# Expert weights of a mixture-of-experts layer in 2 MB transfers with 16 KB runs per partition, ring of eight slots

### Which function is being tuned?

```python
def reference(x, c, w_ada, b_ada, ...):
    for l in range(DEPTH):                                     # DEPTH = 1
        mod = jax.nn.silu(c) @ w_ada[l] + b_ada[l]
        shift_m, scale_m, gate_m, shift_f, scale_f, gate_f = [m[:, None, :] for m in jnp.split(mod, 6, axis=-1)]
        h = rmsnorm(x, g_pre_mix[l]) * (1 + scale_m) + shift_m
        y = hybrid_mixer(h, w_in[l], conv_w[l], a_log[l], dt_bias[l], g_dn_out[l],
                         w_br_a[l], w_br_b[l], w_o[l])
        x = x + gate_m * rmsnorm(y, g_post_mix[l])
        h = rmsnorm(x, g_pre_ffn[l]) * (1 + scale_f) + shift_f
        y = routed_moe(h, w_router[l], b_router[l], w_gu[l], b_gu[l], w_down[l], b_down[l])
        x = x + gate_f * rmsnorm(y, g_post_ffn[l])
    return x

def routed_moe(h, w_router, b_router, w_gu, b_gu, w_down, b_down):
    ...
    logits = (x @ w_router).astype(jnp.float32) + b_router.astype(jnp.float32)
    top_val, top_idx = lax.top_k(logits, TOP_K)                # TOP_K = 4 of 32 experts
    top_w = jax.nn.softmax(top_val, axis=-1)
    ...
    def expert_block(args):
        tok, e = args
        gu = x[tok] @ w_gu[e] + b_gu[e]
        gate = jnp.minimum(gu[:, :D_FF], SWIGLU_LIMIT)
        up = jnp.clip(gu[:, D_FF:], -SWIGLU_LIMIT, SWIGLU_LIMIT)
        act = (up + 1) * gate * jax.nn.sigmoid(SWIGLU_ALPHA * gate)
        return act @ w_down[e] + b_down[e]
    ...
```

### What was edited?

The expert weights come in transfers of 2 MB: four for w_gu and two for w_down, into a ring of eight slots of 2 MB, so the capacity stays at 16 MB. Each partition gets one run of 16 KB that is contiguous in memory. For that, partition p holds rows 8p to 8p+7 of a weight matrix in place of rows p, p+128 and so on, and what is multiplied with them is stored in the matching order: the normalized tokens and the router's weights, the activations between w_gu and w_down, and the bias b_gu, which comes in sixteen transfers in place of one. TensorE signals a slot as used after two steps of w_gu or four of w_down. The buffers hT and rows become one buffer and one slot, the two halves of mod another. The mixer's units of 1 MB have their own semaphores (arrived), and their reuse follows from the semaphores of the work itself, without TensorE's waits for its own results (finish_turn is gone). The router's transposes wait for both halves of a token tile, and the transposes of a job for both copies of the result.

```diff
--- before.py
+++ after.py
@@ -37,14 +37,14 @@
 
 BLK = 256
 UNIT = KD * BLK
-GU_UNITS = KD
-DN_UNITS = KF // 2
+GU_UNITS = KD // 2
+DN_UNITS = KF // 4
 UPE = GU_UNITS + DN_UNITS
-RING = 16
+RING = 8
 OUT_BANK = 4
 GROUP = 4
 LAPS = GROUP * UPE // RING
-OWN = 12
+OWN = 6
 MIX_RING = 6
 
 
@@ -111,15 +111,15 @@
         B = [ctx.enter_context(nc.psum_tensor(f"bank{i}", [P, 512], F32)) for i in range(8)]
 
 
-        ring = sb("ring", [P, OWN * UNIT])
+        ring = sb("ring", [P, OWN * 2 * UNIT])
         cst = sb("cst", [P, NCONST])
-        hT = sb("hT", [P, KD * S])
+        hr = sb("hr", [P, KD * S + 2 * D])
+        hT, rows = hr[:, 0:KD * S], hr[:, KD * S:KD * S + 2 * D]
         qkv = sb("qkv", [P, 3 * H * S])
         zT = sb("zT", [P, H * S])
         mbx = sb("mbx", [P, 3 * H * S])
...
@@ -190,6 +190,11 @@
         ffn = gv[1]
         gus = ffn[:, 0:1024]
         ysb = ffn[:, 1024:1536]
+
+        def chunks(n):
+
+            return gus.rearrange("p (f x) -> p x f", f=KF)[:, 64 * n:64 * n + 64, :]
+
         cab = ffn[:, 1536:1536 + NT * P]
...
@@ -256,14 +261,17 @@
 
             return sum(reader(n) == reader(plan[use]) for n in plan[:use + 1])
 
+        def mix_slot(i):
+            return ring[:, i * UNIT:(i + 1) * UNIT]
+
         def slot(i):
             if i < OWN:
-                return ring[:, i * UNIT:(i + 1) * UNIT]
-            return (hT[:, :], rows[:, :], mod[:, D:3 * D], mod[:, 3 * D:5 * D])[i - OWN]
+                return ring[:, i * 2 * UNIT:(i + 1) * 2 * UNIT]
+            return (hr[:, :], mod[:, D:5 * D])[i - OWN]
 
         def landed_count(g):
 
-            return 16 * (g // RING + 1) + (16 * ROUNDS if g % RING < MIX_RING else 0)
+            return 16 * (g // RING + 1)
 
         def unit_source(i):
             kind, c = units[i]
...
 
         def wait_used(engine, i):
 
-            rows_so_far = sum(kind == "row" for kind, _ in units[:i + 1])
-            if units[i][0] == "row":
-                engine.wait_ge(s["row_v"], rows_so_far)
+            kind = units[i][0]
+            if kind == "row":
+                engine.wait_ge(s["row_v"], sum(k == "row" for k, _ in units[:i + 1]))
+            elif kind in ("bra", "brb"):
+                engine.wait_ge(s["ya_ps"], 4 if i < BR0 + 2 else 8)
+            elif kind == "o":
+                engine.wait_ge(s["mix_ps"], i - O0 + 1)
             else:
-                engine.wait_ge(s["unit_used"], i + 1 - rows_so_far)
+                name = max((n for n in UNIT_OF if UNIT_OF[n] <= i), key=UNIT_OF.get)
+                if kind == "ada" and i == UNIT_OF[name]:
+                    engine.wait_ge(s["ada_half"], int(name[-1]) + 1)
+                else:
+                    engine.wait_ge(s["proj"], turns(name))
 
         block = ctx.enter_context(nc.Block())
 
@@ -297,23 +313,22 @@
 
                 u, dst = g % UPE, slot(g % RING)
                 if u < GU_UNITS:
-                    src = A["w_gu"][bass.ds(e, 1), u * P:(u + 1) * P, :].rearrange("e p n -> p (e n)")
+                    src = A["w_gu"][bass.ds(e, 1), :, :].rearrange("e (p d) n -> p (e d n)", p=P)[:, u * 4 * F:(u + 1) * 4 * F]
                 else:
                     v = u - GU_UNITS
-                    src = A["w_down"][bass.ds(e, 1), v * 2 * P:(v + 1) * 2 * P, :].rearrange("e (f p) n -> p (e f) n", p=P)
-                    dst = dst.rearrange("p (f n) -> p f n", f=2)
+                    src = A["w_down"][bass.ds(e, 1), :, :].rearrange("e (p f) n -> p (e f n)", p=P)[:, v * 4 * D:(v + 1) * 4 * D]
                 sp.dma_start(dst, src).then_inc(landed[g % RING], 16)
 
             for i in range(NU):
                 if i == O0:
 
                     sp.wait_ge(s["scratch_dead"], 1)
-                    for g in range(MIX_RING, OWN):
+                    for g in range(MIX_RING // 2, OWN):
                         load(0, g)
                 if i >= MIX_RING:
                     wait_used(sp, i - MIX_RING)
-                v = slot(i % MIX_RING).rearrange("p (k n) -> p k n", k=4 if units[i][0][:2] == "br" else KD)
-                sp.dma_start(v, unit_source(i)).then_inc(landed[i % MIX_RING], 16)
+                v = mix_slot(i % MIX_RING).rearrange("p (k n) -> p k n", k=4 if units[i][0][:2] == "br" else KD)
+                sp.dma_start(v, unit_source(i)).then_inc(arrived[i % MIX_RING], 16)
                 if i == 0:
                     sp.dma_start(wba[:, :].rearrange("p (k n) -> p k n", k=KD),
                                  A["w_in"][:, 2048:2056].rearrange("(k p) n -> p k n", p=P)).then_inc(s["wba_in"], 16)
@@ -331,14 +346,14 @@
                     sp.wait_ge(used[u], jobs)
                     load(e0 + g // UPE, g)
 
-            for g in (*range(MIX_RING), *range(OWN, RING)):
-                if g < MIX_RING:
-                    wait_used(sp, NU - MIX_RING + g)
+            for g in (*range(MIX_RING // 2), *range(OWN, RING)):
+                if g < OWN:
+                    wait_used(sp, NU - MIX_RING + 2 * g)
+                    wait_used(sp, NU - MIX_RING + 2 * g + 1)
                 elif g == OWN:
                     sp.wait_ge(s["lg_ps"], NT)
+                    sp.wait_ge(s["x1"], NT)
                 elif g == OWN + 1:
-                    sp.wait_ge(s["x1"], NT)
-                elif g == OWN + 2:
                     sp.wait_ge(s["h2"], 4)
                 load(g // UPE, g)
             sp.wait_ge(s["tab_v"], 1)
@@ -364,8 +379,7 @@
             for t in range(NT):
                 pool.dma_start(xs[:, t * D:(t + 1) * D], A["x"][t * P:(t + 1) * P, :]).then_inc(s["x2_in"], 16)
             pool.dma_start(rbr, A["b_router"][0:1, :].partition_broadcast(P)).then_inc(s["x2_in"], 16)
-            pool.dma_start(wrt[:, :].rearrange("p (k n) -> p k n", k=KD),
-                           A["w_router"].rearrange("(k p) n -> p k n", p=P)).then_inc(s["x2_in"], 16)
+            pool.dma_start(wrt[:, :], A["w_router"].rearrange("(p k) n -> p (k n)", p=P)).then_inc(s["x2_in"], 16)
             pool.wait_ge(s["ob_a"], H)
             for i, n in enumerate(("g_post_mix", "g_pre_ffn", "g_post_ffn")):
                 pool.dma_start(mbx[:, i * D:(i + 1) * D], A[n][0:1, :].partition_broadcast(P)).then_inc(s["rows_in"], 16)
@@ -373,7 +387,11 @@
             pool.memset(mbx[:, 2 * D:3 * D], 0.0).then_inc(s["zero_b"], 1)
             pool.wait_ge(s["zero_b"], 1)
             pool.dma_start(bdn[0:NE, :], A["b_down"]).then_inc(s["bdn_in"], 16)
-            pool.dma_start(bgu, A["b_gu"]).then_inc(s["bgu_in"], 16)
+            bias_in = A["b_gu"].rearrange("(l f) (v b e) -> v b l f e", f=KF, v=2, e=NE)
+            for b in range(KF):
+                for v in range(2):
+                    pool.dma_start(bgu[16 * b:16 * b + 16, v * KF * NE:(v + 1) * KF * NE].rearrange("l (f e) -> l f e", e=NE),
+                                   bias_in[v, b]).then_inc(s["bgu_in"], 16)
 
 
         @block.scalar
@@ -590,7 +608,7 @@
             act.sem_inc(s["sg_rdy"], 2)
             with act.Fori(0, J) as j:
                 act.wait_ge(used[GU_UNITS - 1], j + 1)
-                act.activation(gus[:, 0:512], B[0][:, :], ACT.Copy).then_inc(s["gu_a"], 1)
+                act.activation(chunks(0), B[0][:, :].rearrange("p (x f) -> p x f", f=KF), ACT.Copy).then_inc(s["gu_a"], 1)
                 act.wait_ge(s["gat"], j + 2)
                 act.activation(xg, B[3][:, :], ACT.Copy).then_inc(s["xg_a"], 1)
...
@@ -973,7 +991,9 @@
                 settle()
                 for q in range(2):
                     a = slice(t * D + q * 512, t * D + (q + 1) * 512)
-                    v.scalar_tensor_tensor(out=gv[0][:, a], in0=gv[1][:, a], scalar=rsc[:, 6 + t:7 + t], in1=SH2[:, q * 512:(q + 1) * 512],
+                    h2_out = gv[0][:, t * D:(t + 1) * D].rearrange("p (k x) -> p x k", k=KD)[:, 64 * q:64 * q + 64, :]
+                    v.scalar_tensor_tensor(out=h2_out, in0=gv[1][:, a].rearrange("p (x k) -> p x k", k=KD), scalar=rsc[:, 6 + t:7 + t],
+                                           in1=SH2[:, q * 512:(q + 1) * 512].rearrange("p (x k) -> p x k", k=KD),
                                            op0=ALU.mult, op1=ALU.add).then_inc(s["h2"], 1)
 
...
+            dve.wait_ge(s["bgu_in"], 256)
...
-                v.tensor_copy(gus[:, 512:1024], B[1][:, :]).then_inc(s["gu_v"], 1)
+                v.tensor_copy(chunks(1), B[1][:, :].rearrange("p (x f) -> p x f", f=KF)).then_inc(s["gu_v"], 1)
...
-                pe.wait_ge(landed[i % MIX_RING], 16 * (i // MIX_RING + 1))
-                return slot(i % MIX_RING).rearrange("p (k n) -> p k n", k=k)
+                pe.wait_ge(arrived[i % MIX_RING], 16 * (i // MIX_RING + 1))
+                return mix_slot(i % MIX_RING).rearrange("p (k n) -> p k n", k=k)
 
...
-
-            def finish_turn(ins, name):
-
-                ins.then_inc(s["proj"], 1)
-                pe.wait_ge(s["proj"], turns(name))
-                pe.sem_inc(s["unit_used"], 1)
...
                     if n == 0:
```

(49 more changed lines are left out.)

### Where does the old version spend its time?

The page is one execution under the profiler, slowest core; times in us unless marked ns, Lnnn a source line. Parts: engine busy times, 40 slices in busy tenths (PEclk is TensorE's granted clock), DMA queues, the critical chain, the costliest instruction groups (busy, mean ns, idle before and its releaser), DMA issues.

```text
span 1353.3 us, 21007 instructions
## 1 busy us (share of the span) xinstructions
PE 1297.8 (96%) x7962; PEld 654.4 (48%) x7963; DVE 425.3 (31%) x1098; ACT 296.7 (22%) x471; POOL 9.3 (1%) x20
## 2 busy tenths in 40 slices
PE   4999999999999999999999999999999999999886
PEld 2788888878833433433433433333343343343332
DVE  1386897332711311221221131131131131131113
ACT  2252002321321221221221122122122122121212
POOL 0010000000000000000000000000000000000000
PEclk9899999999899999999999999999999999999999
DMA  9766488167389999999999999569999999999996
GB/s 312 261 207 201 136 270 275 68 258 266 156 319 417 417 418 418 417 417 418 418 418 418 418 418 417 207 242 419 418 418 395 420 417 417 417 418 418 418 418 251
DMA packets 130701, 468.62 MB, mean 346 GB/s; under 512 B 8800, under 2 KB 61168, under 8 KB 97776
## 3 DMA queue, kind: packets, MB, share of 16 engines
q1 hardware_dynamic: 127408, 460.39, 86.1%
q0 software_dynamic: 1648, 6.60, 1.3%
q10 hardware_dynamic: 1616, 1.23, 0.4%
HBM read 467.13 MB, written 1.05 MB: 346 GB/s over the span
## 4 chain that ended last, share of the span: by engine, by line
PE 71%; SPq 18%; DMA 8%; issue 2%; DVE 2%; ACT 1%; DVEq 0%; ACTq 0%
PE bank L1610 25%; SPq L305 17%; PE bank L1643 13%; PE bank L1193 12%; DMA ring<-in_w_gu 4%; PE bank L1593 4%; PE bank L1578 3%; PE bank L1512 2%; DMA ring<-in_w_ada 2%; DMA mod<-in_w_gu 2%; PE bank L1478 2%; PE bank L1624 2%; PE bank L1375 1%; PE bank L1633 1%; PE bank L1387 1%
## 5 line engine op out<-in xcount | busy, mean ns | idle before, releaser
L1610 PE MATMUL bank<-ring,oT 128*64 128x512 f32 x1792 | 396.1, 594 | 12.1 <-DMA ring<-in_w_gu 12.1
L1610 PEld LDWEIGHTS bank<-ring,oT 128*64 128x64 f32 x1792 | 126.5, 137 | 275.7 <-issue 239.7
L1140 DVE COPY gates<-bank 128x512 f32<-128x512 f32 x37 | 25.6, 692 | 654.8 <-PE bank L1610 654.8
L1643 PE MATMUL bank<-ring,oT 128*64 128x512 f32 x928 | 205.5, 595 | 0.0
L1193 PE MATMUL bank<-hT,ring 128*128 128x256 f32 x640 | 142.7, 380 | 0.6 <-PE bank L1193 0.6
L1193 PEld LDWEIGHTS bank<-hT,ring 128*128 128x128 f32 x640 | 120.3, 190 | 19.7 <-issue 4.1
L593 ACT ACTIVATE gates<-bank 128x512 f32<-128x512 f32 x37 | 22.1, 597 | 465.5 <-PE bank L1610 465.5
L1643 PEld LDWEIGHTS bank<-ring,oT 128*64 128x64 f32 x928 | 64.2, 137 | 120.6 <-issue 117.3
L1593 PE MATMUL bank<-gates 64*128 64x512 f32 x304 | 75.5, 615 | 0.7 <-ACT gates L602 0.7
L1578 PEld LDWEIGHTS bank<-cst,qkv 128*128 128x128 bf16 x1824 | 55.3, 98 | 31.1 <-issue 31.1
L1610 PE MATMUL bank<-mod,oT 128*64 128x512 f32 x288 | 65.7, 594 | 3.3 <-DMA mod<-in_w_gu 3.3
(11 more groups left out here) (314 smaller groups left out, 1072.7 us busy)
## 6 DMA issues: line engine op xcount, KB each, us to landing
ring<-in_w_gu SPq DMA_DIRECT2D x192, 1024.0 KB, 18.5
ring<-in_w_down SPq DMA_DIRECT2D x96, 1024.0 KB, 21.9
mod<-in_w_gu SPq DMA_DIRECT2D x32, 1024.0 KB, 19.4
ring<-in_w_ada SPq DMA_DIRECT2D x24, 1024.0 KB, 7.9
ring<-in_w_in SPq DMA_DIRECT2D x22, 1024.0 KB, 9.3
hT<-in_w_gu SPq DMA_DIRECT2D x16, 1024.0 KB, 20.0
rows<-in_w_gu SPq DMA_DIRECT2D x16, 1024.0 KB, 18.1
mod<-in_w_down SPq DMA_DIRECT2D x16, 1024.0 KB, 21.6
```

The costliest lines, as they stand in the source:

```text
L1610: ins = pe.matmul(B[n][64 * half:64 * half + 64, :], xg[:, u * SLOTS:(u + 1) * SLOTS], w[:, half * F + n * 512:half * F + (n + 1) * 512], ...
L1643: ins = pe.matmul(B[2][64 * half:64 * half + 64, :], actT[:, f * SLOTS:(f + 1) * SLOTS], w[:, (f % 2) * D + half * 512:(f % 2) * D + (half ...
```

### What were the times without the change?

| what | value |
|---|---|
| time, median of 3 runs | 1355.45 us (1354.63 to 1356.05) |
| time of the profiled execution | 1355.57 us |
| span of its profile | 1353.3 us |
| TensorE busy | 1297.8 us, 96% |
| VectorE busy | 425.3 us, 31% |
| ScalarE busy | 296.7 us, 22% |
| moved by the DMA engines | 468.62 MB, mean 346 GB/s |
| transfers of w_gu and w_down | 384 of 1024 KB |
| matmuls with w_gu (L1610), w_down (L1643) | 2368 and 1184 instructions |

### Did it help?

The kernel now needs 1.1% less time.

The changed kernel takes 1341.35 us (median of 4 runs, 1339.59 to 1342.66) beside 1355.75 us of the kernel before in the same comparison. The ratio is 0.9891, 95% interval 0.9873 to 0.9909: faster by 14.4 us, where 5.5 us had been forecast. The profiled execution has a span of 1338.5 us, 14.8 us less than before.

What follows compares the result with a forecast made beforehand. From 376 us, DMA transfers were taken to bound two stretches, TensorE the one between. 1355.45 + 7.6 (coarser slots) - 12 (faster rate) - 1 (mixer drains) = 1350 us, range 1340 to 1364.

Steps and rivals of the forecast that it cites:

- under 1 us: Mixer, ahead of the experts: a few drains of TensorE go, a gain estimated at under 1 us.
- 7.6 us for slots of 2 MB: Expert weights: coarser slots free later and start work later; 1.9 us per stream start and end, 7.6 us lost.
- the two stretches that transfers bind: 376 to 845 us and 1045 to 1340 us, where DMA engines at share 1.01 were taken as the bound.
- 3.8 each: Each transfer-bound stretch: 1.9 us charged where its stream starts and 1.9 us where it ends.
- 12 us, at most 17.5, for the rate: Both stretches: 16 KB runs give 427 GB/s against 417, worth 17.5 us; two thirds, about 12 us, counted.
- part of the dip in rate had another cause: Expert weight stream: the caution behind counting only two thirds of the 17.5 us, about 12 us.
- 2.3% had been forecast: Both stretches, 764 us: rate from 417 to 427 GB/s with 16 KB runs, 2.3% or 17.5 us.
- about 10 us of waiting: First stretch, 376 to 845 us: 2947 TensorE instructions where the unbound pace gives 3011, about 10 us of waiting.
- The 20 us read for the second stretch: 1045 to 1340 us: 1762 TensorE instructions where the unbound pace gives 1894, about 20 us of waiting.
- a dip of 410 beside 421 GB/s in each period: About ten of each thirty microseconds at 410 GB/s, taken as w_down's 4 KB runs; w_gu with 8 KB 421.
- The strided copies lie in slack: Strided copies, held like the sixteen bias transfers to lie in slack; no term for them in the sum.

### Why was the prediction wrong?

**The main cause of the measured gain is the mixer, and the prediction gave it under 1 us.** It took the waits of TensorE for its own results, which the change drops from the mixer, for a trifle. There are 32 of them (26 projections, two pairs of branch products, four turns of the output projection). The kernel before with only these waits and the signals behind them gone, and its expert weights untouched, took 1345.29 us beside 1356.36: 11.1 us, where the whole change gave 14.4 (10.1 of 14.8 in the spans of the traces). In the traces the output projection ends at 340.42 us before, at 330.38 in that kernel and at 329.86 in the changed one. The changed kernel with the waits put back ended it at 336.23, with waits and signals at 340.00, and took 1352.06 us. So a turn cost 0.31 us on average, (340.42 - 330.38) / 32, of which the wait is about 0.20 and the separate signal about 0.12. This is the term that was mis-sized: 32 x 0.31 = 10 us in place of under 1. Between the projection's end and the first expert work about 0.9 us were given back (30.55 us before, 31.41 after), so 9.7 us arrive at the experts.

**Why the term looked small.** The list of TensorE's waits in the mixer of the kernel before puts only 0.2 to 0.3 us on each, scattered over many lines, the largest of them 1.2 us for four. None of them is among the costly groups. Added up, those whose releaser is TensorE itself are 22 stops with 6.0 us of idle time; in the kernel with only the mixer's part changed none of them is left. TensorE binds the mixer for most of its length (98 us busy of the 100 from 100 to 200), so its stops reached the end nearly whole.

By the Trainium skill, "TensorE: Matmul & The Clock Gate", section "Step-by-step: what each phase is for", the drain of one matmul overlaps the filling for the next as long as the sequencer goes on issuing. The traces agree: the 128 instructions of the output projection take 27.63 us in one piece and 28.93 us with four waits for completion in it.

**The experts: the sum held, in part by luck.** The prediction charged 7.6 us for slots of 2 MB, because TensorE starts later on each piece and frees it later. The changed kernel with the old order of rows, so with the coarse slots and without the long runs, needed 971.2 us from the first w_gu block's end to the end of the program, the kernel before 963.4: 7.7 us. About 4.3 of them fall in the first of the two stretches that transfers bind and 3.4 in the second, where 3.8 each had been charged. The prediction counted 12 us, at most 17.5, for the rate. Long runs took that time from 971.2 to 958.3 us, 12.9 net of what the strided copies cost. Together 4.4 us had been forecast for the experts and 5.1 were measured.

The size of the rate's term was right for another reason than the one given. It was cut from 17.5 to 12 us in case part of the dip in rate had another cause. But the rate rose in full: a job bound by transfers went from 30.12 to 29.37 us, 2.5% where 2.3% had been forecast, which over the 764 us of both stretches would be 19 us. That only 12.9 arrived has two likely reasons, both on TensorE's side. With coarse slots and short runs its waits in the first stretch were 9.2 us in all and 0.35 are left, so there was hardly more to gain; and the strided copies took up to 4 us back. No run separates the two. That they came to about a third of the term is luck. The reading of the first stretch was off as well: the number of instructions was taken to show about 10 us of waiting in the kernel before, and the distances between its gathers show 4.8 (2.28 and 2.56). The 20 us read for the second stretch are there, 19.6.

**The rate follows the length of the runs, not the size of the transfers.** The prediction drew this from a dip of 410 beside 421 GB/s in each period. Three kernels show it in the time of a job that is bound by transfers of 12.58 MB. With 1024 runs of 8 KB and 1024 of 4 KB it takes 30.12 us; with 1536 of 8 KB, in transfers of 1 MB in the new order, 29.82; with 768 of 16 KB 29.37. Divided over sixteen engines these are 128, 96 and 48 runs for an engine, so both steps give 9.4 ns for a run saved (0.30 us / 32 and 0.45 us / 48). The first step changes the order of the rows too; the second keeps it. Transfers of 2 MB with the old runs left the job at 30.1 us.

**"The strided copies lie in slack" missed by a little.** ScalarE's copy of the w_gu result went from 0.60 to 1.35 us and VectorE's from 0.69 to 1.34. A gather of 1.41 us stood beside them, and the wait of TensorE grew by 0.14 us in it. A job bound by TensorE takes 25.58 us in place of 25.45, and 25.45 again with contiguous copies. Over the 31 such jobs that is 4 us at most, since a loss ahead of a job that waits for transfers can vanish in its wait. So the long runs by themselves gave between 12.9 and 17 us; no kernel had them with contiguous copies. The sixteen bias transfers are issued from 308.9 to 317.3 us, long before the first job at 366, and no wait for them shows.

**What stays open.** The 0.9 us behind the output projection, in one trace of each kernel. From the projection's end to the end of the first w_gu block it is 49.44 us before and 50.30 after. With the mixer's part alone it is 49.92, so half of the loss comes without strided token copies or new waits of the router. With slots of 2 MB and the old order of rows, which has the router's wait for both halves, it is 49.74, so that wait shows no cost. The last 0.6 us go with the new order (strided token copies, router's weights, bias) and were not separated further.

### What carries over to other kernels?

Where an engine is the bound of a stage, look for waits of that engine for itself and multiply: thirty stops of a third of a microsecond, invisible in the list of costly groups, were worth nearly twice the reorganized weight stream (9.7 us against 5.1). If the engine must tell others that a piece is free, let the last instruction of the work carry the increment, and let the loader wait for that semaphore, so that the engine neither waits nor issues a signal of its own. Larger transfers into the same total of buffers cost time at both ends of each stretch that transfers bind (7.7 us here in all); only the longer contiguous runs that came with them paid here.

### What did the runs show of the hardware?

A run costs each DMA engine 9.4 ns beside its bytes, worked out from jobs of 30.12, 29.82 and 29.37 us with runs from 4 KB to 16 KB. Where transfers ran without a break, the stream reached 429 to 430 GB/s. The profile counts 83376 packets on the weights' queue with 16 KB runs and 124336 with short runs at the same transfer size: 40960 fewer, as many as there are fewer runs (32 x 1280). The Trainium skill, "DMA: Bandwidth & Descriptors", section "Why small descriptors are slow (HBM only)", has a fixed overhead for each packet; that agrees in kind, and the size here is the measured one. The section "Specifications" of that page in the Trainium skill has a limit of about 358 GB/s from HBM for each core, half of what the memory stack gives to two cores. The 430 GB/s of this trace, with the kernel on one core, stand above it, and the measurement decides.

A copy of 128 x 512 float32 from PSUM that writes its elements 512 bytes apart takes about twice as long as a contiguous one: 1.33 in place of 0.69 us on VectorE, 1.35 in place of 0.60 us on ScalarE. The Trainium skill, "SBUF — State Buffer", section "Door 1: The DMA port swizzle (why `[64,N]` ≈ `[32,N]`)", has lines of 16 bytes in SBUF and a penalty for each access that goes to a new one; the trace agrees that such a pattern is slower, and can't show the line's size.

A semaphore raised by TensorE in an instruction of its own, behind a wait for its own matmul, adds on average 0.12 us to the 0.20 of the wait, even where nobody listens (32 places; the output projection ended at 329.86 us without either, at 336.23 with the waits, at 340.00 with both).
